# PEER layer: the first half of v's columns by dense products of streamed tiles instead of gathered rows

## The chip, the core and the metric

One core of one Trainium2 chip runs the whole program. The metric is the device time of one launch in microseconds (us). Three runs of the kernel before took 3404.91, 3401.13 and 3404.21 us: median 3404.21 us.

## What is computed

Two transformer blocks over 256 tokens of width 2048, all in fp32. The change touches only the last layer, PEER. Each token chooses 16 experts for each of 8 heads out of 16384 (two lists of 128 sub-keys, so expert = 128·i + j); each expert is one row of the table `u` and one of the table `v`:

```python
s = einsum('thpc,hpnc->thpn', q, sub_keys)          # q = hb @ w_query
top_s, top_i = top_k(s, 16)
cand_s = top_s[:, :, 0, :, None] + top_s[:, :, 1, None, :]
cand_i = top_i[:, :, 0, :, None] * 128 + top_i[:, :, 1, None, :]
best_s, best_j = top_k(cand_s, 16); idx = cand_i at best_j
g = softmax(best_s)
a = gelu(einsum('thkd,td->thk', u[idx], hb))
out = h + einsum('thk,thkd->td', g * a, v[idx])
```

So every token has 128 slots (8 heads x 16), each with a row of `u` for a dot product with the token's `hb`, and a row of `v` that is added to `h` with the coefficient g·a.

## The kernel before, in words

The 256 tokens lie in two tiles of 128 partitions, so one slot of one tile is one gather: an indirect DMA of GpSimd that fetches 128 rows of 8 KB, one for each token, 1 MB in all. There are 2 x 128 such slots and two tables: 512 gathers.

Everything up to the `query` product is a chain of weight-streaming products (SyncE loads 512 KB tiles, ScalarE and GpSimd split them into two parts, TensorE multiplies) and stays as it is. During `query` the sub-key scores become ready four heads' lists at a time (`s_sc`), and VectorE picks the experts: `choose(t, c)` serves two heads of one tile, 32 slots, and raises `s_ix0`; a gather of these slots waits for it.

Then the work goes by half tiles of 64 slots (`hx` 0 to 3), u before v:

- GpSimd issues all gathers in order (`gather`, L728, the issue itself is L736) into 16 row buffers in eight pairs. A pair is filled again when its reader has raised `rows_used[n]`.
- VectorE forms the 64 dot products (`dot_products`, L1924, one pass over 2048 elements each, L1932), then `coefs` (gates and GELU), then adds half of the v rows to `h`: `weigh_rows`, L1955, one multiply-add over 2048 elements each (L1962).
- TensorE adds the other half of the v rows: a diagonal matrix of the coefficients (made by ScalarE, L1297) times the row buffer, four fp32 products of 512 columns a row (L2586), summed in PSUM and added to `h` by `add_sums` (L1973).
- Between the v rows of one half tile, VectorE chooses the experts of the next one (two calls of `choose`, L1883 to L1921).

```python
for hx in range(2 * TILES):
    dot_products(hx)
    coefs(hx)
    for i in range(ROUNDS):
        weigh_rows(hx, i)
        if i < 2 and hx + 1 < 2 * TILES: ... choose(t, c)
```

Each fp32 product is recorded as two MATMUL instructions.

## Time and profile before

| | |
|---|---|
| three runs | 3404.91, 3401.13, 3404.21 us (median 3404.21) |
| profiled execution, span first to last instruction | 3402.5 us, 1.7 us under that median |
| first dot product of the PEER layer | 2134.3 us after the span's start |
| busy over the span: TensorE, VectorE, ScalarE, GpSimd | 2507.2, 1781.8, 1081.7, 2364.1 us |
| bytes read from HBM | 860.24 MB, of which 536.97 MB on GpSimd's queue |

The profiled execution is one execution, with a span of its own; the page gives no other time for it, so a sum of durations from its rows is set against 3402.5 us and the 1.7 us are added at the end. The page's second part cuts the span into 40 slices of 85 us: from the 25th slice on the DMA line shows 9 in every slice, at 427 GB/s. Before that it shows 3 to 7. All that the change touches lies in this last third. Busy times are sums over instructions; waiting and DMA-issuing of SyncE are not in them.

### The profile page before, as it was taken

To read this page: it belongs to the slowest core of one execution; us is meant where nothing else is said; L and a number is where in the kernel's file an instruction comes from. 1 tells how busy PE (TensorE), PEld (TensorE's weight loads), DVE (VectorE), ACT (ScalarE), POOL (GpSimd) and SP (SyncE) were. 2 spreads that over 40 slices of the span, in tenths; PEclk is the share of its full clock that TensorE was granted. 3 is DMA by queue.
4 is the path that set the end of the run, shared out by engine and by line. 5 is a ranking of instruction groups with operands and counts; after the bars stand their busy time and mean duration, and the time that the engine had idled before them with its cause. 6 is when DMAs were issued, how large, how long until landed. Compare 5 with 4: busy or idle time off the path is not lost.

```text
span 3402.5 us, 42238 instructions
## 1 busy us (share of the span) xinstructions
PE 2507.2 (74%) x15833; PEld 1974.7 (58%) x15833; DVE 1781.8 (52%) x2456; ACT 1081.7 (32%) x2108; POOL 2364.1 (69%) x1677
## 2 busy tenths in 40 slices
PE   7999996989999999989999899108503730571077
PEld 5777885779988998889988679103201310230032
DVE  4375656242200223220412446997797879778954
ACT  6444424464444444454546554000000100000000
POOL 7400316859999999987866579886687578568853
PEclk9999997999999999999999999559856965796589
DMA  5684300546655665555544346999999999999998
GB/s 180 206 237 145 105 3 26 185 123 183 185 191 187 183 183 185 187 153 161 161 131 125 117 164 206 396 427 427 427 428 427 427 427 427 428 426 427 427 427 344
DMA packets 241376, 868.10 MB, mean 255 GB/s; under 512 B 18940, under 2 KB 21484, under 8 KB 174886
## 3 DMA queue, kind: packets, MB, share of 16 engines
q0 software_dynamic: 73776, 536.97, 37.5%
q1 hardware_dynamic: 163414, 316.11, 30.6%
q10 hardware_dynamic: 4016, 12.75, 1.3%
q8 instruction: 106, 1.74, 0.2%
...
HBM read 860.24 MB, written 2.10 MB: 253 GB/s over the span
## 4 chain that ended last, share of the span: by engine, by line
PE 50%; POOL 19%; DMA 11%; DVE 7%; issue 4%; ACT 1%; DVEq 0%; ACTq 0%; POOLq 0%; SPq 0%
PE acc L2022 20%; PE acc L2032 19%; DMA zone<-in_peer_v,zone 10%; POOL lasting L736 10%; POOL zone L736 9%; PE acc L2028 3%; PE acc L2160 3%; PE acc L2586 2%; POOL w_lo L616 1%; DVE lasting L1962 1%; DMA lasting<-in_peer_u,zone 1%; PE acc L2475 1%; DVE zone L1568 0%; PE acc L2069 0%; DVE x_lo L1697 0%
## 5 line engine op out<-in xcount | busy, mean ns | idle before, releaser
L616 POOL TENSOR_TENSOR w_lo<-lasting,w_hi 128x512 fp32r<-128x512 f32 x1024 | 1372.4, 1359 | 276.0 <-ACT w_hi L785 257.3
L785 ACT ACTIVATE w_hi<-lasting 128x512 fp32r<-128x512 f32 (+1 forms) x1184 | 741.3, 631 | 903.6 <-PE acc L2022 457.0
L2586 PE MATMUL acc<-zone,lasting 128*128 128x512 f32 x512 | 256.3, 655 | 694.3 <-ACT lasting L1297 643.4
L2586 PEld LDWEIGHTS acc<-zone,lasting 128*128 128x128 f32 x512 | 105.2, 210 | 841.6 <-ACT lasting L1297 505.2
L2032 PE MATMUL acc<-x_hi,w_hi 128*128 128x256 f32 (+1 forms) x1856 | 305.5, 286 | 11.5 <-DVE x_lo L1697 4.3
L736 POOL DMA_INDIRECT zone<-in_peer_v,zone x128 | 192.2, 1502 | 165.6 <-DVE lasting L1962 73.6
L1932 DVE CUSTOM_DVE_ANT_0 zone<-zone 128x2048 f32<-128x2048 f32 x128 | 293.4, 2292 | 21.9 <-DMA zone<-in_peer_u,zone 7.1
L1932 DVE CUSTOM_DVE_ANT_0 zone<-lasting,zone 128x2048 f32<-128x2048 f32 x128 | 293.5, 2293 | 21.0 <-DMA lasting<-in_peer_u,zone 8.6
L2032 PE MATMUL acc<-x_lo,w_hi 128*128 128x256 f32 (+1 forms) x1856 | 298.6, 283 | 0.0
L2032 PE MATMUL acc<-x_hi,w_lo 128*128 128x256 f32 (+1 forms) x1856 | 298.3, 283 | 0.0
L2586 PE MATMUL acc<-lasting 128*128 128x512 f32 x512 | 247.8, 635 | 64.9 <-DMA zone<-in_peer_v,zone 38.2
L736 POOL DMA_INDIRECT lasting<-in_peer_u,zone x128 | 248.5, 1942 | 58.4 <-issue 36.9
L736 POOL DMA_INDIRECT zone<-in_peer_u,zone x128 | 256.7, 2005 | 42.7 <-issue 37.8
L2032 PEld LDWEIGHTS acc<-x_hi,w_hi 128*128 128x128 f32 x1856 | 255.0, 189 | 19.1 <-issue 7.7
L2032 PEld LDWEIGHTS acc<-x_lo,w_hi 128*128 128x128 f32 x1856 | 255.3, 189 | 0.0
L2032 PEld LDWEIGHTS acc<-x_hi,w_lo 128*128 128x128 f32 x1856 | 254.4, 189 | 0.0
L736 POOL DMA_INDIRECT lasting<-in_peer_v,zone x128 | 199.5, 1558 | 72.7 <-issue 35.6
L1289 ACT ACTIVATE zone<-zone 128x64 f32<-128x64 f32 x4 | 1.0, 256 | 744.7 <-DVEq L1936 744.7
L2022 PE MATMUL acc<-w_hi,x_hi 128*128 128x512 f32 (+1 forms) x672 | 216.0, 403 | 19.5 <-DVE w_lo L1379 8.8
L2586 PEld LDWEIGHTS acc<-lasting 128*128 128x128 f32 x512 | 101.3, 203 | 209.4 <-issue 196.3
L2022 PE MATMUL acc<-w_hi,x_lo 128*128 128x512 f32 (+1 forms) x672 | 211.1, 396 | 0.0
L2022 PE MATMUL acc<-w_lo,x_hi 128*128 128x512 f32 (+1 forms) x672 | 209.6, 393 | 0.0
...
## 6 DMA issues: line engine op xcount, KB each, us to landing
...
lasting<-in_w_up SPq DMA_DIRECT2D x128, 512.0 KB, 3.8
lasting<-in_w_down SPq DMA_DIRECT2D x128, 512.0 KB, 3.6
...
```

The lines of the kernel that those rows point to most:

```text
L616: pool.tensor_tensor(w_lo[:, k, 0:width], ring[:, slot, s % SLOT_SLABS, 0:width], w_hi[:, k, 0:width].bitcast(FP32), ALU.subtract).then_in ...
L736: pool.indirect_dma_start(out=rows_buf[2 * n + k], out_offset=None, in_=A[table][0], in_offset=bass.IndirectOffsetOnAxis(ap=experts[:, hx ...
L785: act.activation(w_hi[:, s % PARTS, 0:width], ring[:, slot, s % SLOT_SLABS, 0:width], ACT.Copy).then_inc(hi_ready, 1)
L1289: act.activation(part, part, ACT.Gelu).then_inc(s_gelu, 1)
L1932: last = dve.tensor_tensor_reduce(out=junk, in0=rows_buf[2 * n + k], in1=hb[:, t], scale=1.0, scalar=0.0, op0=ALU.mult, op1=ALU.add, accum ...
L1962: last = STT(h[:, t], rows_buf[2 * n + k], coef[:, t, slot:slot + 1], h[:, t], ALU.mult, ALU.add)
L2022: last = pe.matmul(bank(banks[t])[:, 0:width], xp[:, s, g.lo + t * P:g.lo + (t + 1) * P], wp[:, k, 0:width], **kw)
L2028: last = pe.matmul(bank(banks[f // 2])[:, f % 2 * SEQ:(f % 2 + 1) * SEQ], wp[:, k, f * P:(f + 1) * P], xp[:, s, g.lo:g.hi], skip_group_che ...
L2032: last = pe.matmul(bank(banks[f])[:, 0:g.hi - g.lo], wp[:, k, f * P:(f + 1) * P], xp[:, s, g.lo:g.hi], **kw)
L2160: return pe.matmul(out, lhsT, rhs, start=start, stop=stop, skip_group_check=check)
L2475: last = pe.matmul(two_out(m), probT2[0:size, m % 2, n * P:(n + 1) * P], v, start=n == 0, stop=n == t + 1)
L2586: last = pe.matmul(bank(4 * t + c), diag[:, n // 2, k], rows_buf[2 * n + k][:, c * CHUNK:(c + 1) * CHUNK], start=hx % 2 == 0 and i == 0 an ...
```

## The change

`u` stays as it is: 256 gathers of 1 MB, but all in one sequence, with 16 buffers at first, then 14 for the rest of tile 0 and 7 for tile 1 (`FIRST_TILE`, `SECOND_TILE`). `v` is cut into two halves of 1024 columns.

- **Columns 1024 to 2047** are gathered as half rows of 4 KB (512 KB a gather), 256 of them, into 4 buffers. The first 72 slots of tile 0 (`V_EARLY`) are gathered in turn with u rows 80 to 151 and go to TensorE by diagonals, two products each. The other 184 come behind the last u row and are added by VectorE, one pass over 1024 elements each.
- **Columns 0 to 1023** are no longer gathered. The whole half table, 128 tiles of 128 rows by 4 KB, is streamed by SyncE and multiplied by a dense matrix of coefficients (128 experts x 128 tokens for each tile of v). 47 tiles are read twice, once for each token tile: 36 of them (`ALONE_BEFORE`) while tile 1's u rows are still going, 11 (`ALONE_BESIDE`) while tile 1's matrix is built, then 47 for tile 1; the other 81 are read once for both. That is 175 loads of 512 KB and 2·(47 + 47) + 4·81 = 512 products of 512 columns.
- **The dense matrix** is built in 64 groups of 4 tokens from one-hot rows: 4 products of 128 columns, read out by ScalarE. ScalarE makes the one-hots of tile 0, VectorE those of tile 1, after its last dot product.
- `choose(1, 0)` is now done before the first dot product, the other five after dots 32, 56, 140, 168 and 198; `coefs` after 66, 129, 220 and 255.

```diff
+        U_SPOTS = [base + 4096, base + 6144, half_rows_at, half_rows_at + D, free_row_at] + [n * D for n in range(4)]
+        U_SPOTS += [X0 + n * D for n in range(4)] + [C_AT + TILES * P * N_KEYS // 2, base, base + D]
+        U_SPOTS += [scores_at, scores_at + D, hb_at]
+        u_rows = [at(spot, D) for spot in U_SPOTS]
+        FIRST_TILE, SECOND_TILE = (5, 7, 8, 13, 4, 6, 0, 1, 9, 10, 11, 12, 14, 15), (5, 7, 8, 13, 4, 16, 18)
+        U_SLOTS = TILES * P
+        U_BUF = [q if q < 16 else FIRST_TILE[(q - 16) % 14] if q < P else SECOND_TILE[(q - P) % 7] for q in range(U_SLOTS)]
+        U_SEM = [b if b < 16 else b - 7 for b in U_BUF]
...
+        half_rows = [at(half_rows_at + n * HALF_D, HALF_D) for n in range(4)]
+        V_EARLY = 72
+        V_AFTER = {80 + k: k for k in range(V_EARLY)}
+        CHOICES = [(0, 0), (0, 1), (1, 0), (0, 2), (0, 3), (1, 1), (1, 2), (1, 3)]
+        CHOSEN = {choice: n + 1 for n, choice in enumerate(CHOICES)}
+        CHOOSE_AFTER = dict(zip((32, 56, 140, 168, 198), CHOICES[3:]))
+        COEFS_AFTER = {66: 0, 129: 1, 220: 2, 255: 3}
...
+        V_SPOTS = [X0, 0, HALF_D, 2 * D, 5 * HALF_D, 3 * D, 7 * HALF_D]
+        ALONE_BEFORE, ALONE_BESIDE = 36, 11
+        ALONE = ALONE_BEFORE + ALONE_BESIDE
+        V_LOADS = [(i, (0,)) for i in range(ALONE)] + [(i, (1,)) for i in range(ALONE)] + [(i, (0, 1)) for i in range(ALONE, N_KEYS)]
+        spot_of = lambda n: (n - ALONE_BEFORE) % len(V_SPOTS)
+        v_tile = lambda n: half_rows[n % 4] if n < ALONE_BEFORE else at(V_SPOTS[spot_of(n)], HALF_D)
...
+            for n, (i, tiles) in enumerate(V_LOADS):
+                if n == 0:
+                    sp.wait_ge(s_wpe, V_EARLY)
+                if n == ALONE_BEFORE:
+                    sp.wait_ge(s_dot, 2 * TILES)
+                if 4 <= n < ALONE_BEFORE:
+                    sp.wait_ge(slab_used, v_used(n - 4))
+                elif n >= ALONE_BEFORE + len(V_SPOTS):
+                    sp.wait_ge(slab_used, v_used(n - len(V_SPOTS)))
+                if n >= 4:
+                    sp.wait_ge(*v_landed(n - 4))
+                sp.dma_start(v_tile(n), A["peer_v_2"][0][i * P:(i + 1) * P, 0:HALF_D]).then_inc(v_landed(n)[0], 16)
...
+            def gather_u(q):
+                t, j, b = q // P, q % P, U_BUF[q]
+                if j % 32 == 0:
+                    pool.wait_ge(s_ix0, CHOSEN[t, j // 32])
+                if U_USE[q]:
+                    pool.wait_ge(s_dotted, U_BEFORE[q] + 1)
...
+            def gather_v(q):
+                t, j, b = q // P, q % P, q % 4
+                if q >= V_EARLY + 4:
+                    pool.wait_ge(s_wdve, q - 4 - V_EARLY + 1)
+                elif q >= V_EARLY:
+                    pool.wait_ge(slab_used, v_used(ALONE_BEFORE - 4 + q - V_EARLY))
+                elif q >= 4:
+                    pool.wait_ge(s_wpe, q - 4 + 1)
+                else:
+                    pool.wait_ge(s_dotted, 4)
...
+            for q in range(7, U_SLOTS):
+                if q == 13:
+                    pool.wait_ge(s_sp, 4)
+                gather_u(q)
+                if q in V_AFTER:
+                    gather_v(V_AFTER[q])
+            for q in range(V_EARLY, U_SLOTS):
+                gather_v(q)
...
+            def one_hots(g):
+                if g >= 2:
+                    act.wait_ge(s_dense, g - 1)
+                for n in range(4):
+                    s_ = 4 * g + n
+                    for k in range(2):
+                        last = act.activation(hot_of(g, k)[:, n], key_no, ACT.Abs, scale=-1.0, bias=keysT[:, k, s_:s_ + 1])
+                step(last)
+                step(act.activation(one_hot[:, g % 2], one_hot[:, g % 2], ACT.Relu, scale=-1.0, bias=1.0))
+                for n in range(4):
+                    s_ = 4 * g + n
+                    last = act.activation(hot_of(g, 1)[:, n], hot_of(g, 1)[:, n], ACT.Copy, scale=coefT[:, 0, s_:s_ + 1])
+                last.then_inc(s_hot, 1)
...
+            def one_hots(g):
+                dve.wait_ge(s_dense, g - 1)
+                for n in range(4):
+                    s_ = 4 * (g - GROUPS // TILES) + n
+                    TS(hot_of(g, 0)[:, n], key_no, keysT[:, 2, s_:s_ + 1], None, ALU.is_equal)
+                    last = TS(hot_of(g, 1)[:, n], key_no, keysT[:, 3, s_:s_ + 1], coefT[:, 1, s_:s_ + 1], ALU.is_equal, ALU.mult)
+                last.then_inc(s_hot, 1)
...
+            for q in range(U_SLOTS):
+                dot_product(q)
+                if q % HALF_ROWS == HALF_ROWS - 1:
+                    dve.nop().then_inc(s_dot, 1)
+                if q in CHOOSE_AFTER:
+                    t, c = CHOOSE_AFTER[q]
+                    if t == 0:
+                        dve.wait_ge(s_sc, c + 1)
+                    choose(t, c)
+                    if c == 3:
+                        split_experts(t)
+                if q in COEFS_AFTER:
+                    coefs(COEFS_AFTER[q])
+            dve.wait_ge(s_keysR, 2)
+            dve.wait_ge(s_coefR, 2)
+            for g in range(GROUPS // TILES, GROUPS):
+                one_hots(g)
+            dve.wait_ge(s_wpe, V_EARLY)
             for c in range(2):
-                dve.wait_ge(s_sc, c + 1)
-                choose(0, c)
-            dve.wait_ge(lo_ready, G["query"].slab(0, 3, SLABS - 1) + 1)
-            for hx in range(2 * TILES):
-                dot_products(hx)
-                coefs(hx)
-                for i in range(ROUNDS):
-                    weigh_rows(hx, i)
-                    if i < 2 and hx + 1 < 2 * TILES:
-                        t, c = (hx + 1) // 2, (hx + 1) % 2 * 2 + i
-                        if t == 0:
-                            dve.wait_ge(s_sc, c + 1)
-                        choose(t, c)
-                    if i == 2 and hx == 2:
-                        add_sums(0)
-            add_sums(1)
+                add_bank(0, 2 + c, 4 + c)
+                dve.drain()
+            for q in range(V_EARLY, U_SLOTS):
+                weigh_half_row(q)
...
+            def v_product(n):
+                i, tiles = V_LOADS[n]
+                pe.wait_ge(*v_landed(n))
+                for t in tiles:
+                    for c in range(2):
+                        last = pe.matmul(bank(2 * t + c), dense[t][:, i], v_tile(n)[:, c * CHUNK:(c + 1) * CHUNK],
+                                         start=i == 0, stop=i == N_KEYS - 1)
+                last.then_inc(slab_used, 1)
...
+            for q in range(V_EARLY):
+                weigh_half_row(q)
+            turn_keys(0)
+            turn_coefs(0)
+            for g in range(GROUPS // TILES):
+                dense_group(g)
+            pe.wait_ge(s_denseR, GROUPS // TILES)
+            for n in range(ALONE_BEFORE):
+                v_product(n)
+            turn_keys(1)
+            turn_coefs(1)
+            for g in range(GROUPS // TILES, GROUPS):
+                dense_group(g)
+                if g % 3 == 2 and (g - GROUPS // TILES) // 3 < ALONE_BESIDE:
+                    v_product(ALONE_BEFORE + (g - GROUPS // TILES) // 3)
+            pe.wait_ge(s_denseR, GROUPS)
+            for n in range(ALONE, len(V_LOADS)):
+                v_product(n)
```

The order of instructions shows it at three places. In the rows, `u_row_dotted` is raised by a dot product, `half_row_weighed_pe` and `half_row_weighed_dve` by the engine that has read a half row.

GpSimd, in the middle of tile 0's u rows, before:

```order
L736 DMA zone<-in_peer_u,zone 128x2048 [waits rows_used1]
L736 DMA zone<-in_peer_u,zone 128x2048
L736 DMA zone<-in_peer_u,zone 128x2048 [waits rows_used2]
L736 DMA lasting<-in_peer_u,zone 128x2048
L736 DMA lasting<-in_peer_u,zone 128x2048 [waits rows_used3]
L736 DMA lasting<-in_peer_u,zone 128x2048
```

and now, from the half row behind u row 82 on:

```order
L820 DMA zone<-in_peer_v,lasting 128x1024 [waits u_row_dotted]
L802 DMA lasting<-in_peer_u,lasting 128x2048 [waits u_row_dotted]
L820 DMA zone<-in_peer_v,lasting 128x1024 [waits u_row_dotted]
L802 DMA zone<-in_peer_u,lasting 128x2048 [waits u_row_dotted]
L820 DMA zone<-in_peer_v,lasting 128x1024 [waits half_row_weighed_pe]
L802 DMA zone<-in_peer_u,lasting 128x2048 [waits u_row_dotted]
L820 DMA zone<-in_peer_v,lasting 128x1024 [waits half_row_weighed_pe]
L802 DMA lasting<-in_peer_u,lasting 128x2048 [waits u_row_dotted]
```

A second gather (`in_peer_v`, 128x1024) stands between every two u gathers; from the fifth on it waits for TensorE to have used the half row four before it. At the end of GpSimd's program, now:

```order
L802 DMA zone<-in_peer_u,lasting 128x2048 [waits experts_ready,u_row_dotted]
L802 DMA zone<-in_peer_u,lasting 128x2048 [waits dots_ready,u_row_dotted]
L802 DMA lasting<-in_peer_u,lasting 128x2048 [waits u_row_dotted] x2
L820 DMA zone<-in_peer_v,lasting 128x1024 [waits slab_used] x4
L820 DMA zone<-in_peer_v,lasting 128x1024 [waits half_row_weighed_dve] x180
```

The last 184 half rows stand behind the last u row. The first 4 wait for the buffers that v tiles used, the others for VectorE.

VectorE, behind the coefficients of a half tile, before:

```order
L1952 TENSOR_TENSOR zone<-zone 128x64 [waits gelu_done,vector_step]
L1962 SCALAR_TENSOR_TENSOR lasting<-zone,lasting 128x2048 [waits vector_step,rows_full1]
L1962 SCALAR_TENSOR_TENSOR lasting<-zone,lasting 128x2048
L1962 SCALAR_TENSOR_TENSOR lasting<-lasting,zone 128x2048 [waits rows_full3]
L1962 SCALAR_TENSOR_TENSOR lasting<-lasting,zone 128x2048
L1962 SCALAR_TENSOR_TENSOR lasting<-lasting,zone 128x2048 [waits rows_full5]
```

and behind those of the last one, the end of the one-hots and what follows, now:

```order
L2097 TENSOR_SCALAR lasting<-lasting 128x128
L2096 TENSOR_SCALAR lasting<-lasting 128x128
L2097 TENSOR_SCALAR lasting<-lasting 128x128
L2096 TENSOR_SCALAR lasting<-lasting 128x128
L2097 TENSOR_SCALAR lasting<-lasting 128x128
L2109 TENSOR_TENSOR lasting<-acc,lasting 128x512 [waits half_row_weighed_pe]
L2109 TENSOR_TENSOR lasting<-acc,lasting 128x512
L2104 SCALAR_TENSOR_TENSOR lasting<-zone,lasting 128x1024 [waits half_row_full0]
L2104 SCALAR_TENSOR_TENSOR lasting<-zone,lasting 128x1024 [waits half_row_full1]
```

No half row of the last 184 is added before the last one-hot of tile 1 is made. TensorE's products behind tile 1's matrix wait likewise for all of it.

## Rows read from the trace of the kernel before

**Rows 1.** Stretches: length; PE, PEld, DVE, ACT, POOL busy us; granted clock, DMA share, GB/s
```profile
2150.00:2200.00 50.00, 0.00 (x0) 0.00 (x0) 47.16 (x42) 0.00 (x0) 43.91 (x21) 0.50 1.01 424
...
2500.00:2600.00 100.00, 0.00 (x0) 0.00 (x0) 93.00 (x81) 0.00 (x0) 87.50 (x42) 0.50 1.01 427
2600.00:2700.00 100.00, 77.26 (x156) 32.22 (x157) 74.56 (x143) 10.37 (x29) 51.08 (x38) 0.89 1.01 427
...
3300.00:3402.00 102.00, 76.55 (x159) 31.37 (x157) 49.51 (x24) 4.16 (x12) 34.47 (x27) 0.93 0.86 360
```

**Rows 2.** The page's third part: DMA queue: packets, MB, share
```profile
q0 software_dynamic: 73776, 536.97, 37.5%
```

**Rows 3.** Groups of instructions by line, 2150 to 3402 us
```profile
L1932 DVE CUSTOM_DVE_ANT_0 zone<-lasting,zone 128x2048 f32<-128x2048 f32 x127 | 291.2, 2293 | 20.9 <-DMA lasting<-in_peer_u,zone 8.6 <-DMA zone<-in_peer_u,zone 0.8 <-issue 0.5
...
L2586 PE MATMUL acc<-zone,lasting 128*128 128x512 f32 x512 | 256.3, 655 | 694.3 <-ACT lasting L1297 643.4 <-DMA lasting<-in_peer_v,zone 25.8 <-DMA zone<-in_peer_v,zone 22.3
...
L1962 DVE SCALAR_TENSOR_TENSOR lasting<-zone,lasting 128x2048 f32<-128x2048 f32 x64 | 150.5, 2351 | 104.5 <-DMA zone<-in_peer_v,zone 101.4 <-issue 0.4 <-DVE zone L1921 0.2
```

**Rows 4.** VectorE's timeline, 2103 to 2200 us: the first dot products
```profile
2134.32 2.29 DVE L1932 CUSTOM_DVE_ANT_0 zone<-zone 128x2048 f32<-128x2048 f32 x1
...
2136.73 2.29 DVE L1932 CUSTOM_DVE_ANT_0 zone<-zone 128x2048 f32<-128x2048 f32 x1
```

**Rows 5.** GpSimd's timeline, 2284 to 2292 us
```profile
2285.89 2.13 POOL L736 DMA_INDIRECT lasting<-in_peer_v,zone  x1 [0.30 <-issue]
2288.32 2.11 POOL L736 DMA_INDIRECT lasting<-in_peer_v,zone  x1 [0.30 <-issue]
2290.73 0.95 POOL L736 DMA_INDIRECT lasting<-in_peer_v,zone  x1 [0.30 <-issue]
```

**Rows 6.** VectorE's timeline, same stretch
```profile
2284.91 2.29 DVE L1932 CUSTOM_DVE_ANT_0 zone<-zone 128x2048 f32<-128x2048 f32 x1
...
2287.32 2.29 DVE L1932 CUSTOM_DVE_ANT_0 zone<-zone 128x2048 f32<-128x2048 f32 x1
...
2289.76 0.22 DVE L1942 TENSOR_REDUCE zone<-zone 128x4 f32<-128x64 f32 x1
...
2292.00 2.35 DVE L1962 SCALAR_TENSOR_TENSOR lasting<-zone,lasting 128x2048 f32<-128x2048 f32 x1 [1.29 <-DMA zone<-in_peer_v,zone]
```

**Rows 7.** VectorE's timeline around a later choice, its first row and the next work
```profile
2366.52 0.30 DVE L1883 MAX8 zone<-zone 128x8 f32<-128x128 f32 x1
...
2384.93 4.78 DVE L1962 SCALAR_TENSOR_TENSOR lasting<-zone,lasting 128x2048 f32<-128x2048 f32 x2
```

**Rows 8.** DMA, 170 to 176 us, 512 KB loads in 4 KB packets
```profile
GB/s 369 300 369 341 355 300 246 246 191 218 382 382 410 355 410 410 437 355 410 437 437 437 437 410 410 437 410 382 437 410 437 437 355 437 328 464 287 314 314 355
...
q1 hardware_dynamic: 652, 2.21, 101.1%
```

**Rows 9.** All engines, 3370 to 3403 us: products at full clock, and the end
```profile
3377.49 7.11 PE L2586 MATMUL acc<-lasting 128*128 128x512 f32 x16 [1.30 <-DMA lasting<-in_peer_v,zone]
...
3397.05 2.48 DVE L1973 TENSOR_TENSOR lasting<-acc,lasting 128x512 f32<-128x512 f32 x4 [0.26 <-issue]
3397.77 2.12 SPq L588 DMA_DIRECT2D out_x<-lasting  x4
```

**Rows 10.** ScalarE's timeline, 2100 to 2360 us: 128x1024, then eight of 128x128
```profile
2137.95 1.02 ACT L1276 ACTIVATE zone<-acc 128x1024 f32<-128x1024 f32 x1 [2.20 <-issue]
...
2290.80 2.45 ACT L1297 ACTIVATE lasting<-lasting,zone 128x128 f32<-128x128 f32 x8 [0.84 <-DVEq L1953]
```

**Rows 11.** VectorE's timeline, 1950 to 2106 us: four of 128x128
```profile
1967.22 1.12 DVE L1335 SCALAR_TENSOR_TENSOR x_lo<-acc,lasting,x_hi 128x128 fp32r<-128x128 f32 x4 [0.89 <-ACT x_hi L867]
```

**Rows 12.** TensorE's timeline, 1945 to 1958 us: fp32 products of 128 columns
```profile
1945.11 1.12 PE L2475 MATMUL acc<-zone 16*128 16x128 f32 x6
```

**Rows 13.** DMA queues, 2105 to 2119 us: both at once
```profile
q1 hardware_dynamic: 1112, 2.15, 45.8%
q0 software_dynamic: 288, 2.10, 40.4%
```

More of the change, by code:

```diff
@@ L404, in build @@
         following = dict(zip(list(G)[:-1], list(G)[1:]))
+        TURNS = sum(g.turns * g.bodies for g in G.values())
         tile_full = [sem(f"tile_full{i}") for i in range(SLOTS)]
@@ L741, in _ @@
[L741 to L742 removed]
+            def gather_u(q):
[4 more added lines that the diff above has]
+                    pool.wait_ge(s_dotted, U_BEFORE[q] + 1)
+                if b == 16:
+                    pool.wait_ge(s_ix0, CHOSEN[0, 3])
+                elif b == 18:
+                    pool.wait_ge(s_dot, 2)
+                pool.indirect_dma_start(
+                    out=u_rows[b], out_offset=None, in_=A["peer_u_2"][0],
+                    in_offset=bass.IndirectOffsetOnAxis(ap=experts[:, t, j:j + 1], axis=0)
+                ).then_inc(u_full[U_SEM[q]], 16)
@@ new lines, in _ @@
+            exp_gates(0)
+            gelu_dots(0)
+            exp_gates(1)
+            act.wait_ge(s_coefs, 1)
+            for q in range(48):
+                diagonal(q)
+            gelu_dots(1)
+            for q in range(48, V_EARLY):
+                if q == P // 2:
+                    act.wait_ge(s_coefs, 2)
+                diagonal(q)
+            exp_gates(2)
+            read_keys(0)
+            read_coefs(0)
+            for g in range(GROUPS // TILES):
+                one_hots(g)
+                if g:
+                    read_dense(g - 1)
@@ new lines, in turn_coefs, with dense_group @@
+            def turn_coefs(t):
+                pe.wait_ge(s_coefs, 2 * t + 2)
+                if t:
+                    pe.wait_ge(s_denseR, GROUPS // TILES)
+                pe.transpose(bank(7)[:, 0:P], coef[:, t], ident).then_inc(s_coefT, 1)
+            def dense_group(g):
+                pe.wait_ge(s_hot, g + 1)
+                if g >= 2:
+                    pe.wait_ge(s_denseR, g - 1)
+                for n in range(4):
+                    last = pe.matmul(bank(6 + g % 2)[:, n * P:(n + 1) * P], hot_of(g, 1)[:, n], hot_of(g, 0)[:, n], start=True, stop=True)
+                last.then_inc(s_dense, 1)
```

252 lines of the change are left out of this document (141 added, 111 removed).

## The prediction

> **What bounds the kernel now.** I read the busy times and the 40 slices first, then cut the last third into stretches. From 2150 us on the DMA engines are 101% busy at 427 GB/s, whichever engine works beside them, and only the last stretch falls to 0.86 [rows 1]. TensorE is idle half of the time there; it may be slow for nothing. What moves is GpSimd's queue of gathers, 536.97 MB [rows 2], 512 times 1.049 MB; at 427 GB/s one takes **2.46 us**, 512 take 1257 us. So the PEER stage is bound by bytes, and the change cuts bytes: u 256 x 1.049 = 268.4 MB, half rows 256 x 0.524 = 134.2 MB, streamed tiles 175 x 0.524 = 91.8 MB, together 494.4 MB.
>
> But other engines stand close behind. A dot product takes 2.29 us and they start every 2.42 us [rows 3, 4]: 256 of them are 620 us against 629 us of u rows. And GpSimd issues one gather every 2.43 us beside them, each recorded as 2.11 to 2.13 us; the first one issued beside the short operations after the last dot takes 0.95 us [rows 5]. Its issue at 2285.89 ends at 2288.02, 0.8 us after the end at 2287.20 of the dot that began at 2284.91 [rows 5, 6]. I read this as a lock: while VectorE reads two operands, **a gather is held until that dot ends; so one gather per dot**, else one per 0.95 + 0.30 = 1.25 us. Before, with one gather per dot, that cost nothing.
>
> The Trainium skill (SBUF — State Buffer, "Who interferes with whom") says that a VectorE instruction with two SBUF inputs contends only with a GpSimd instruction that reads SBUF, and it infers that a tensor_tensor does not hold up descriptor generation. The rows show that the indirect gather is held (2.11 against 0.95 us). By the inference, pairs of stage 2 would cost the DMA's time and the sum would be 37 us smaller; that is part of the third rival.
>
> **The change, stage by stage.** Up to 2134.3 us, where the first dot product starts now [rows 4], only `choose(1, 0)` is new, ahead of the dots. A choice takes from 2366.52 to 2384.93 = **18.4 us** [rows 7].
>
> *Half rows and tiles.* Their packets are 4 KB. The only stretch with such loads moved 2.21 MB in 6 us at 101.1%, 364 GB/s, with a dip in it; its even slices show 410 [rows 8]. Bounds: 364 GB/s (1.44 us for 512 KB) and the 427 of the 8 KB rows (1.23). I take 410, **1.28 us**, nearest to the undisturbed slices.
>
> *Stage 1, dots 0 to 65* (GpSimd is then 14 rows ahead, at row 80). VectorE: one choice, 66 dots at 2.42, two choices, coefficients 1.8 (2289.76 to 2292.00 with its wait [rows 6]): 18.4 + 159.7 + 36.8 + 1.8 = 217 us. The DMA needs 75 x 2.46 = 184 us (5 rows came during `query`), so it idles 33 us: buffers are full. VectorE's choices, before under the v rows, are now in its way. Bounds: 184 (the DMA's) and 222 (dots at 2.46, the pace of the queue, and a wait or two).
>
> *Stage 2, 72 pairs of a u row and a half row.* DMA: 2.46 + 1.28 = 3.74 us a pair, 269 us. Lock: two gathers, two dots, 4.84 us, 348 us. VectorE gets one u row per pair, so it waits; after a dot the u gather takes 0.8 us, 0.3 later the half row's begins, free only if no dot has started in these 1.1 us. At 3.74 a pair the mean gap is 1.3 us: barely enough, often missed. I take the middle, 4.25: **306 us**. TensorE's part of a half row, 4 instructions of 7.11 / 16 = 0.444 us [rows 9], 1.78 us, and ScalarE's diagonal (0.31) are hidden in it; without this cover they would add nothing until a pair fell below 1.8.
>
> *Stage 3, u rows 152 to 255.* 104 x 2.46 = 256 us and 36 tiles by SyncE, 46 us: 302. Two choices fall here with only seven buffers: 17.2 us of rows against a choice of 18.4, a dot of 2.4 and some 3 of issue and landing before the first refill moves. 0 to 25 us each; I take 15, since tiles fill some: **332**. Beside it ScalarE makes tile 0's one-hots: eight of 128x128 2.45 us, one of 128x1024 1.02, four more 1.23, reading out 512 columns about 0.6 [rows 10], waits between them some 0.9, so 6.2 us a group, 198 us for 32. VectorE's third `coefs`, after dot 220, waits for the GELU that ScalarE does only then; dot 220 is reached about 68 x 2.46 + 30 + 8 = 205 us after the start of stage 3. Cost nothing, but by a hair.
>
> *Stage 4, tile 1's matrix.* Coefficients, turning them: 5 us. Then 32 groups: VectorE 8 operations of 128x128 at 1.12 / 4 = 0.28 [rows 11], 2.24 us a group, 72 us; TensorE 8 instructions at 1.12 / 6 = 0.19 [rows 12], 48 us, and 11 tiles of 1.78, 68. The larger: **77 us** (bounds 55 and 100; with the engines' hand-offs hidden, or not). The half rows wait for VectorE, the tiles for seven buffers: 22 transfers, 28 us, the DMA idles 49.
>
> *Stage 5, 47 tiles for tile 1, 81 for both, 180 half rows.* The 7 loaded tiles take TensorE 12 us. Two queues full at once get about equal shares, 2.15 and 2.10 MB [rows 13]: a tile then comes every 2.56 us, 40 of them in 102 us. Then TensorE needs 8 x 0.444 = 3.56 us a tile, 288 us, while the DMA has 216 transfers, 276 us: TensorE is the bound at the end. Together **403 us**; the DMA alone would need 301 x 1.28 = 385. VectorE's half pass, 2351 / 2 ns [rows 3], 180 x 1.3 = 234 us, and GpSimd's issues, 1.3 us each, are below both. The clock: at 77% busy TensorE was granted 0.89 on the mean, at nothing 0.50 [rows 1]; busy throughout it should stay at 2.4 GHz (0.444 us is that level).
>
> *End.* Four additions and the stores as now, from 3397.05 to 3402.5 [rows 9]: 6 us.
>
> Sum: 2134.3 + 217 + 306 + 332 + 77 + 403 + 6 = 3475.3 us of span; + 1.7 us to the median: **3477 us**, 2.1% slower. In a word: 77 us fewer of transfer (1257 against 629 + 431 x 1.28 = 1180), but some 160 us in which the queues run empty (33 + 37 + 30 + 49 + 18), where there were next to none.
>
> **Rivals.**
> 1. *ScalarE is late.* If a group takes over 6.4 us, dot 221 waits, and with it GpSimd (seven buffers). At 7.3 us a group 32 x 1.1 = 35 us, less 7 of slack = 28: 3505. For it: a strided read of PSUM and hand-offs that no row shows. 0.18.
> 2. *4 KB packets at 364 GB/s.* 431 transfers at 0.16 more, all but a few on the path: + 65, 3542. For it the mean of [rows 8], against it its slices. 0.13.
> 3. *The queues stay fed* (the other side). The mechanism is in stages 2, 3 and 5: if the gaps between dots do let two gathers through and a choice is covered by seven buffers and tiles, then 217 + 269 + 302 + 60 + 385 + 6 = 1239, 3375, 0.9% faster. It decides when the idle time falls below about 90 us. For it: the DMA never starved in the trace. Against it: stage 1 and stage 4 alone idle 80. 0.09.
> 4. *TensorE becomes the bound outright.* At the lower clock (granted 0.50, 1.2 GHz) a product would take twice the time, stage 5 some 600 us and the whole 3670. No row shows that clock at full work. 0.02.
>
> **The numbers.** Forecast 0.55 (3435 to 3500), rivals 0.18, 0.13, 0.09, 0.02; 0.03 that part of rival 3 brings it within 0.2%, about what a measurement of this kernel can tell from no change. The range reaches from stage 2 at the DMA's price and 25 us less in stages 3 and 4 (3415) to rival 2 (3550). Faster 0.09, same 0.03, slower 0.88.
>
> **What would show it.** Dot products from about 2153 us with rows 0 to 65 done by 2351; in the next 300 us DMA shares of 0.85 to 0.95, GpSimd's gathers at 2.1 us beside dots; dips at three choices; the last dot near 2990; then 75 us with a share of 0.35; TensorE busy to the end, its last product at 3470. It is wrong if stage 2 runs at 3.74 a pair, if a 4 KB transfer takes other than 1.28 us, or if dot 221 waits for ScalarE.

## The result, and the profile after

The changed kernel takes **3480.96 us** (median of 4 runs, 3471.67 to 3484.39) against 3404.51 us for the kernel before on the same chip (4 runs). The ratio is 1.0225, 95% interval 1.021 to 1.024: slower by 2.2%, 4.0 us from the forecast of 3477. The profiled execution took 3479.03 us with a span of 3477.3 us.

The page of the changed kernel, in parts: busy times, the two DMA queues, and the groups of the new work (instructions, busy us, mean ns, idle time ahead of them and what ended it).

```profile
PE 2728.6 (78%) x16639; PEld 2096.5 (60%) x16639; DVE 1782.7 (51%) x2790; ACT 1249.6 (36%) x2534; POOL 2224.8 (64%) x1677
...
q1 hardware_dynamic: 188614, 407.87, 37.6%
q0 software_dynamic: 73776, 402.75, 28.8%
...
L820 POOL DMA_INDIRECT zone<-in_peer_v,lasting x256 | 280.7, 1096 | 322.2 <-DVE lasting L2104 287.6
...
L2768 PE MATMUL acc<-lasting,dense 128*128 128x512 f32 x880 | 391.4, 599 | 20.5 <-DMA lasting<-in_peer_v 19.8
...
L2104 DVE SCALAR_TENSOR_TENSOR lasting<-zone,lasting 128x1024 f32<-128x1024 f32 x184 | 236.4, 1285 | 178.8 <-DMA zone<-in_peer_v,lasting 177.3
```

GpSimd's queue carries 402.75 MB where it carried 536.97 [rows 2]: u 268.4 and half rows 134.2. VectorE's total is what it was (1781.8 before): its 128 full passes over v rows have become 184 half passes and the one-hots. The last group shows that VectorE waits for half rows (177.3 us) three quarters as long as it works on them (236.4), and GpSimd waits 287.6 us for VectorE to free their buffers. 74 us of these are the wait for the one-hots of tile 1 ahead of the fifth late half row; the rest belongs together with VectorE's 177.3, as the end of the kernel shows below.

Stretches that answer to [rows 1], cut by the stages of the prediction (length; PE, PEld, DVE, ACT, POOL busy us; granted clock, DMA share, GB/s):

```profile
2150.00:2350.00 200.00, 0.00 (x0) 0.00 (x0) 188.25 (x264) 1.79 (x3) 126.49 (x63) 0.50 0.82 335
2350.00:2650.00 300.00, 160.59 (x288) 54.34 (x289) 215.91 (x243) 31.22 (x76) 245.88 (x148) 0.89 0.98 392
2650.00:2988.00 338.00, 140.90 (x406) 83.23 (x404) 276.17 (x345) 168.11 (x455) 184.99 (x105) 0.70 0.92 382
2988.00:3056.00 68.00, 54.90 (x302) 40.52 (x302) 61.53 (x259) 19.40 (x33) 0.00 (x0) 0.93 0.42 134
3056.00:3100.00 44.00, 38.08 (x83) 14.97 (x84) 21.83 (x17) 0.00 (x0) 18.15 (x18) 1.00 0.97 380
3100.00:3150.00 50.00, 39.74 (x81) 13.55 (x80) 25.70 (x21) 0.00 (x0) 18.95 (x21) 1.00 1.03 420
3150.00:3200.00 50.00, 46.41 (x105) 19.16 (x104) 25.68 (x20) 0.00 (x0) 18.56 (x20) 1.00 1.03 419
3200.00:3400.00 200.00, 200.00 (x467) 88.55 (x467) 115.63 (x90) 0.00 (x0) 92.14 (x91) 1.00 1.01 388
3400.00:3477.00 77.00, 44.62 (x104) 19.40 (x103) 48.72 (x40) 0.00 (x0) 36.28 (x33) 0.81 0.86 315
```

Read the DMA share of each line as what it leaves empty: 200 x 0.18 = 36 us, 6, 27, 39, then next to nothing until 3400, and 11 at the end: some 120 us, where the kernel before left 14 in its last 102 us and none before.

The shares alone do not close the account, because a queue that is thinly fed can show a full share at a lower rate: from 3200 to 3400 us the share is 1.01 at 388 GB/s, just before it is 1.03 at 419. So count by the rate. Against the 427 GB/s of the kernel before, the first line moved 200 x 335 / 427 = 157 us worth of bytes and lost 43 us; the others lost 25, 36, 47, then 7 in the three short ones, 18 and 20. That is 195 us in all, where the kernel before lost 16, in its last 102 us. Fewer bytes save 104 us over the same stretch (528 MB from 2150 us on before, 483 now). 195 - 16 - 104 = 75 us is the growth of the span, from 3402.5 to 3477.3.

The dips inside the third line are two choices of VectorE, after dots 168 and 198, from a finer cut:

```profile
2300.00:2350.00 50.00, 0.00 (x0) 0.00 (x0) 46.66 (x93) 1.79 (x3) 26.21 (x13) 0.50 0.70 280
2350.00:2400.00 50.00, 21.87 (x32) 7.16 (x32) 46.74 (x45) 4.49 (x12) 43.73 (x21) 0.70 0.94 351
2450.00:2500.00 50.00, 25.75 (x53) 9.11 (x54) 31.60 (x27) 5.39 (x14) 41.78 (x28) 1.00 1.02 425
2600.00:2650.00 50.00, 27.00 (x48) 9.36 (x49) 43.90 (x87) 4.75 (x10) 34.63 (x21) 0.90 0.91 355
2700.00:2750.00 50.00, 19.01 (x73) 16.36 (x74) 46.91 (x88) 49.34 (x133) 27.02 (x14) 0.50 0.75 307
2800.00:2850.00 50.00, 28.33 (x68) 14.54 (x68) 45.31 (x64) 20.01 (x52) 29.80 (x14) 0.74 0.66 266
2900.00:2950.00 50.00, 26.86 (x56) 9.11 (x55) 31.47 (x29) 0.38 (x1) 12.21 (x13) 1.00 1.02 425
```

The line of 2450 and the last one are a mix of u rows with half rows, and of u rows with streamed tiles: 425 GB/s, where u rows alone had 427. A transfer of 512 KB in 4 KB packets so takes 0.524 MB / 425 GB/s = 1.23 us beside u rows, and 1.25 at the 420 GB/s of 3100 to 3150 us, where nothing but 4 KB packets moves.

**What ended last.** TensorE's last row, and VectorE's last ones:

```profile
3424.72 19.90 PE L2768 MATMUL acc<-lasting,dense 128*128 128x512 f32 x46
```

```profile
3468.51 1.28 DVE L2104 SCALAR_TENSOR_TENSOR lasting<-zone,lasting 128x1024 f32<-128x1024 f32 x1 [0.51 <-DMA zone<-in_peer_v,lasting]
3469.89 2.48 DVE L2109 TENSOR_TENSOR lasting<-acc,lasting 128x512 f32<-128x512 f32 x4
```

TensorE is done at 3444.6 us; the half rows go on for 25 us more. The chain that ended last, in order of time (start, us, what), says why:

```profile
3182.84 1.30 DVE lasting L2104
3184.14 0.26 issue
3184.40 8.41 DMA zone<-in_peer_v,lasting
3192.81 0.02 issue
3192.83 1.30 DVE lasting L2104
3194.13 0.26 issue
3194.39 8.12 DMA zone<-in_peer_v,lasting
```

It is a ring: a pass frees a buffer, its next half row is issued and lands 8.4 us later, the pass over it takes 1.3, in all 10.0 us for one turn of four buffers, 2.5 us a half row. Over stage 5 the 179 gathers from 3056.26 to 3463.41 us come every 2.27 us. Neither VectorE (115.63 of 200 us busy from 3200 on) nor GpSimd (92.14) is full in that ring. In the turn shown here the DMA is: it moves 419 GB/s, and part of the 8.4 us seems to be queueing beside the streamed tiles: with the tiles through, from 3444.29 to 3463.41 us, the last ten half rows come every 1.9 us. From 3200 us on it moves 388 GB/s, so there the four buffers hold the half rows back while it has room.

### The profile page after: what moved, and what is told of

Read it like the earlier page. It is cut to its first block, busy times and chain, and to the rows that moved or that the text cites. A ratio compares the mean times of both kernels' runs of the same rounds, so it can differ in the third digit from the quotient of the medians.

```text
span 3477.3 us, 45110 instructions
## 1 busy us (share of the span) xinstructions
PE 2728.6 (78%) x16639; PEld 2096.5 (60%) x16639; DVE 1782.7 (51%) x2790; ACT 1249.6 (36%) x2534; POOL 2224.8 (64%) x1677
## 3 DMA queue, kind: packets, MB, share of 16 engines
q0 software_dynamic: 73776, 402.75, 28.8%
## 4 chain that ended last, share of the span: by engine, by line
PE 48%; DVE 17%; DMA 17%; POOL 6%; issue 3%; ACT 1%; DVEq 0%; ACTq 0%; POOLq 0%
PE acc L2172 19%; PE acc L2182 18%; DMA zone<-in_peer_v,lasting 12%; DVE zone L2071 7%; DMA lasting<-in_peer_u,lasting 4%; PE acc L2178 3%; PE acc L2310 2%; POOL zone L802 2%; POOL zone L820 2%; POOL lasting L802 2%; DVE lasting L2104 2%; PE acc L2733 1%; PE acc L2625 1%; DMA zone<-in_peer_u,lasting 1%; PE acc L2750 1%
## 5 line engine op out<-in xcount | busy, mean ns | idle before, releaser
L820 POOL DMA_INDIRECT zone<-in_peer_v,lasting x256 | 280.7, 1096 | 322.2 <-DVE lasting L2104 287.6
L2733 PE MATMUL acc<-zone,lasting 128*128 128x512 f32 x288 | 160.9, 686 | 356.5 <-DMA zone<-in_peer_v,lasting 356.0
L2768 PE MATMUL acc<-lasting,dense 128*128 128x512 f32 x880 | 391.4, 599 | 20.5 <-DMA lasting<-in_peer_v 19.8
L802 POOL DMA_INDIRECT zone<-in_peer_u,lasting x128 | 239.2, 1869 | 146.9 <-DVE zone L2071 112.3
L2733 PEld LDWEIGHTS acc<-zone,lasting 128*128 128x128 f32 x288 | 54.2, 209 | 462.6 <-issue 449.0
L2071 DVE CUSTOM_DVE_ANT_0 zone<-lasting,zone 128x2048 f32<-128x2048 f32 x128 | 293.4, 2292 | 73.6 <-DMA lasting<-in_peer_u,lasting 61.6
L2104 DVE SCALAR_TENSOR_TENSOR lasting<-zone,lasting 128x1024 f32<-128x1024 f32 x184 | 236.4, 1285 | 178.8 <-DMA zone<-in_peer_v,lasting 177.3
L802 POOL DMA_INDIRECT lasting<-in_peer_u,lasting x128 | 237.6, 1856 | 117.1 <-DVE zone L2071 83.2
L2768 PEld LDWEIGHTS acc<-lasting,dense 128*128 128x128 f32 x880 | 163.8, 190 | 238.9 <-issue 175.1
L2172 PE MATMUL acc<-w_hi,hid_lo 128*128 128x512 f32 x640 | 199.6, 401 | 0.0
```

The lines of the kernel that those rows point to most:

```text
L802: pool.indirect_dma_start(out=u_rows[b], out_offset=None, in_=A["peer_u_2"][0], in_offset=bass.IndirectOffsetOnAxis(ap=experts[:, t, j:j + ...
L820: pool.indirect_dma_start(out=half_rows[b], out_offset=None, in_=v_halves, in_offset=bass.IndirectOffsetOnAxis(ap=half_rows_no[:, t, j:j + ...
L2071: dve.tensor_tensor_reduce(out=junk, in0=u_rows[b], in1=hb[:, t], scale=1.0, scalar=0.0, op0=ALU.mult, op1=ALU.add, accum_out=dots[:, t, j ...
L2104: STT(h[:, t, HALF_D:], half_rows[b], coef[:, t, j:j + 1], h[:, t, HALF_D:], ALU.mult, ALU.add).then_inc(s_wdve, 1)
L2172: last = pe.matmul(bank(banks[t])[:, 0:width], xp[:, s, g.lo + t * P:g.lo + (t + 1) * P], wp[:, k, 0:width], **kw)
L2733: last = pe.matmul(bank(4 + c), diag[:, q % 4], half_rows[q % 4][:, c * CHUNK:(c + 1) * CHUNK], start=q == 0, stop=q == V_EARLY - 1)
```

## The experiments

Each ran on one chip together with the kernel before, whose median differs a little from chip to chip (3400.3 to 3403.0 us), so the ratios are what is compared: 1.0225 for the change as it stands. One hundredth is 34 us.

**e1. Tile 1's choices left out.** Tile 1 takes tile 0's rows:

```diff
             def choose(t, c):
+                if t:
...
+                    dve.tensor_copy(half_rows_no[:, 1, js], half_rows_no[:, 0, js])
+                    dve.tensor_copy(experts[:, 1, js], experts[:, 0, js]).then_inc(s_ix0, 1)
+                    dve.wait_ge(s_ix0, CHOSEN[t, c])
+                    return
```

> The four choices of tile 1 are left out: its slots take the rows that tile 0 chose (two short copies each), so the output is another. Theory (the time went where VectorE's choices leave the queues empty): choose(1,0), ahead of the first dot product, is worth its whole 18 us, since stage 1 is VectorE's; the one after dot 140 about 5 us, those after dots 168 and 198 about 12 and 17 us by the DMA shares of 0.75 and 0.66 there. Together some 52 us, less 2 to 4 for the copies: 3430 to 3435 us. Rival (the choices are hidden anyway and the time is that of bytes and of TensorE's products): 3475 to 3481.

3423.88 us, ratio 1.0059 (1.0041 to 1.0078): 1.66 hundredths, 56 us less, a little more than the 46 to 51 that 3430 to 3435 would be. The six runs spread over 24 us (3409.57 to 3433.84), more than those of any other kernel here. The dips of 0.75 and 0.66 are gone (1.01 and 1.02 in the same stretches). The theory holds: four choices of 18 us cost 56 us of the whole.

**e2. The same choices among the pairs**, where the rows of one pair are 3.7 us apart and VectorE needs 2.4:

```diff
-        CHOICES = [(0, 0), (0, 1), (1, 0), (0, 2), (0, 3), (1, 1), (1, 2), (1, 3)]
+        CHOICES = [(0, 0), (0, 1), (0, 2), (0, 3), (1, 0), (1, 1), (1, 2), (1, 3)]
-        CHOOSE_AFTER = dict(zip((32, 56, 140, 168, 198), CHOICES[3:]))
+        CHOOSE_AFTER = dict(zip((32, 56, 80, 98, 116, 134), CHOICES[2:]))
...
-            for t, c in CHOICES[:3]:
+            for t, c in CHOICES[:2]:
```

> All four choices of tile 1 are made among the pairs, after dots 80, 98, 116 and 134, where 14 row buffers are in flight and VectorE waits for data. Theory: a choice of 18.4 us is covered there by up to 14 rows of 2.46 us in the queue; the gain is nearly that of leaving them out, 40 to 52 us: 3430 to 3440, and the DMA share between 2350 and 2650 us stays at 0.9 or more. Rival (VectorE has no room there: the lock on gathers and 4.0 us a pair were its limit too): each costs 10 us or more among the pairs, so 3455 or later, with dips of the DMA share at each choice.

3441.24 us, ratio 1.0118 (1.01 to 1.0136): 36 us less, just short of the 40 to 52 that were expected.

```profile
2550.00:2600.00 50.00, 28.73 (x52) 9.73 (x50) 39.44 (x89) 5.22 (x13) 33.26 (x24) 0.91 0.94 369
2700.00:2750.00 50.00, 19.82 (x77) 17.16 (x78) 46.98 (x41) 49.39 (x135) 43.90 (x21) 0.50 1.01 427
2800.00:2850.00 50.00, 29.11 (x68) 13.79 (x68) 37.92 (x39) 14.05 (x37) 30.36 (x18) 0.82 1.01 424
```

The same 73 us of work cost 20 us among the pairs and 56 where the change had put them. The 72 pairs take 295 us here (2338.03 to 2633.14) and 277 with the choices left out (2344.91 to 2621.85): the 18 us between them are most of these 20.

**e3. Six buffers for the late half rows**, the two new ones in the place of the one-hots:

```diff
-        half_rows = [at(half_rows_at + n * HALF_D, HALF_D) for n in range(4)]
+        half_rows = [at(half_rows_at + n * HALF_D, HALF_D) for n in range(4)] + [at(D, HALF_D), at(D + HALF_D, HALF_D)]
+        V_BUF = [q % 4 if q < V_EARLY else (q - V_EARLY) % 6 for q in range(TILES * P)]
...
-                if q >= V_EARLY + 4:
-                    pool.wait_ge(s_wdve, q - 4 - V_EARLY + 1)
+                if q >= V_EARLY + 6:
+                    pool.wait_ge(s_wdve, q - 6 - V_EARLY + 1)
+                elif q >= V_EARLY + 4:
+                    pool.wait_ge(s_dense, GROUPS)
```

> The last 184 half rows get six buffers in place of four. Theory as predicted (TensorE is the bound at the end): 3476 to 3484, no change beyond noise. Rival, as the trace of the change reads (TensorE's last product ends at 3444.6 us, the half rows go on to 3469 at 2.3 us each, four buffers against a round trip of 9.2 us): they come at up to 1.5 times the pace, end before TensorE, and the time is TensorE's end and 6 us, 3455 to 3465; TensorE itself ends 0 to 12 us later, as the tiles get a smaller share of the DMA in their first 100 us.

3451.23 us, ratio 1.0146 (1.0126 to 1.0165): 27 us less. VectorE's last rows now show it waiting for TensorE's last product:

```profile
3437.60 5.42 DVE L2107 SCALAR_TENSOR_TENSOR lasting<-zone,lasting 128x1024 f32<-128x1024 f32 x4
3446.07 2.48 DVE L2112 TENSOR_TENSOR lasting<-acc,lasting 128x512 f32<-128x512 f32 x4 [3.05 <-PE acc L2771]
```

TensorE ends at 3446.0, 1.4 us later than with four buffers, and from 3200 to 3400 us the DMA moves 418 GB/s in place of 388. So the prediction's "TensorE is the bound at the end" is true of this kernel and was not of the changed one.

**e4. 24 tiles alone instead of 36** ahead of tile 1's matrix:

```diff
-        ALONE_BEFORE, ALONE_BESIDE = 36, 11
+        ALONE_BEFORE, ALONE_BESIDE = 24, 11
```

> 24 tiles instead of 36 are loaded and multiplied alone before tile 1's matrix: 12 loads of 512 KB less, 15 us of transfer less in front of the last dot product, and 12 tiles more to be done for both, 21 us more for TensorE behind it. Theory as predicted (TensorE is the bound at the end): 3484 to 3490. Rival (the round trip of the half rows' four buffers sets the end): the end moves with the last dot product, 3464 to 3468, while TensorE ends some 6 us later than at 36, near 3451.

3460.24 us, ratio 1.0168 (1.0146 to 1.019): 19 us less. More work for TensorE behind the last dot product and yet an earlier end:

```profile
3450.32 4.04 DVE L2104 SCALAR_TENSOR_TENSOR lasting<-zone,lasting 128x1024 f32<-128x1024 f32 x3 [0.87 <-DMA zone<-in_peer_v,lasting]
3454.46 2.48 DVE L2109 TENSOR_TENSOR lasting<-acc,lasting 128x512 f32<-128x512 f32 x4
```

The half rows still end last. TensorE's last product ends at 3437.9, 7 us earlier: it was given 21 us more, but it started 18 us sooner, as 12 transfers less stand ahead of the last dot product, and behind the matrix it idles 14 us in place of 21 (it was busy 39.74 of 50 us in the row of 3100 above). The expected end of TensorE, near 3451, was too late for that reason. Both tests refute the last step of the prediction.

**e5. Short half rows.** The early half rows are 128 columns wide, so that the other 896 of each are left out; one run, for its trace:

```diff
+            v_bits = A["peer_v_2"][0].rearrange("e (c d) -> (e c) d", c=16)
...
-                    out=half_rows[b], out_offset=None, in_=v_halves,
+                    out=half_rows[b] if q >= V_EARLY else half_rows[b][:, 0:P], out_offset=None, in_=v_halves if q >= V_EARLY else v_bits,
```

> The 72 early half rows are gathered 128 columns wide instead of 1024 (other rows of the table, so the output is another): in stage 2 only the u rows load the DMA, and every u row still has a second gather beside it. Theory (a gather is held until the dot product that runs ends): GpSimd sets the pace, 4.84 us a pair while dots run without a gap, and not under about 3.4 us (a dot of 2.29, 0.8 until the held gather ends, 0.3 to the next) once VectorE waits; DMA share 0.6 to 0.75, 72 pairs in 245 to 348 us. Rival (no lock, as tensor_tensor would not hold descriptor generation): the pairs run at the DMA's 2.5 us, share 0.95 or more, 72 in 180 us, and GpSimd's gathers there are 1 us long.

3480.79 us, the same as with full half rows within what runs differ by, with an eighth of their bytes; the 72 pairs take 292 us against 288. GpSimd's timeline in it:

```profile
2501.14 0.96 POOL L821 DMA_INDIRECT zone<-in_peer_v,lasting  x1 [0.30 <-issue]
2502.41 2.13 POOL L802 DMA_INDIRECT zone<-in_peer_u,lasting  x1 [0.30 <-issue]
2504.84 0.96 POOL L821 DMA_INDIRECT zone<-in_peer_v,lasting  x1 [0.30 <-issue]
2506.11 2.50 POOL L802 DMA_INDIRECT zone<-in_peer_u,lasting  x1 [0.31 <-issue]
```

and its stretch:

```profile
2450.00:2600.00 150.00, 89.36 (x154) 30.00 (x155) 90.06 (x81) 16.35 (x40) 126.23 (x79) 0.88 0.85 287
```

The DMA share is 0.85, so bytes do not set this pace: 1.049 + 0.066 MB at 287 GB/s is 3.9 us a pair. GpSimd does, with one held gather and one free one: 2.2 + 0.3 + 0.96 + 0.3 = 3.8 us; 126.23 us busy and 79 gaps of 0.3 us fill its 150.

The Trainium skill (SBUF — State Buffer, "Who interferes with whom") infers that a tensor_tensor, the plain VectorE operation with two SBUF inputs, does not hold up descriptor generation. For an indirect gather the traces disagree. Beside a dot product it takes 2.1 to 2.5 us, against 0.96 us. And beside a tensor_tensor of 0.69 us over 128x512, which began at 2129.53 us in the changed kernel, the gather of 2129.77 took 1.27 us and ended 0.8 us after that operation, as the held ones do after a dot product.

The share that I had expected, 0.6 to 0.75, was too low: the second gather of a pair nearly always finds the gap.

With the full half rows the same rhythm stands, and the DMA's 3.70 us a pair lies beside it:

```profile
2501.71 0.95 POOL L820 DMA_INDIRECT zone<-in_peer_v,lasting  x1 [0.30 <-PE acc L2733]
2502.96 2.20 POOL L802 DMA_INDIRECT zone<-in_peer_u,lasting  x1 [0.30 <-issue]
2505.46 0.94 POOL L820 DMA_INDIRECT zone<-in_peer_v,lasting  x1 [0.30 <-PE acc L2733]
```

**e6. Half of the one-hots.** For every second group of tile 1 VectorE makes one comparison of 128x128 instead of eight operations; the rest of these groups is left out:

```diff
                 dve.wait_ge(s_dense, g - 1)
+                if g % 2:
+                    TS(hot_of(g, 0)[:, 0], key_no, keysT[:, 2, 4 * (g - 32):4 * (g - 32) + 1], None, ALU.is_equal).then_inc(s_hot, 1)
+                    return
                 for n in range(4):
```

> Of tile 1's 32 groups VectorE makes the one-hots of every second one only and a single 128x128 comparison for the others (the output is another). Theory (stage 4 is VectorE's 1.8 us a group): 1.0 us a group on the mean, stage 4 is 36 to 42 us instead of 67, and the whole moves with it, 3450 to 3457 us. Rival (TensorE's groups, its 11 tiles and ScalarE's reading set stage 4's pace): no change, 3476 to 3484.

3473.58 us, ratio 1.0204 (1.0186 to 1.0222): 7 us less, not 24 to 31, and the interval overlaps that of the change as it stands (1.021 to 1.024). The theory, that stage 4 shrinks with VectorE's operations, falls. VectorE's waits from 2995 to 3045 us (us in total, times, longest):

```profile
DVE lasting L2099 <- PE acc L2753: 14.9, 14, 1.5
DVE lasting L2095 <- PE acc L2753: 5.6, 5, 2.7
```

Against 4.7 us in the changed kernel: much of what VectorE no longer works, it waits. Its one-hots have two buffers, and TensorE puts a tile's product of 1.9 us between its groups; that this is the reason is read from the trace and was not tested by itself. Stage 4 (first group to first product behind the matrix) shrinks from 65 to 59 us. So VectorE is busy 61.53 of the 68 us as the kernel stands, but a floor some 6 us lower stands behind it.

**e7. The choices among the pairs and the six buffers.**

> The choices among the pairs and the six half-row buffers together. Where both theories hold, the last dot product comes at 2926 us as with the first alone, TensorE's last product near 3403 us as there, and the half rows no longer end behind it: 3406 to 3413 us, 0.1 to 0.3% above the kernel before on this chip. Rival (TensorE loses what the half rows gain, or the half rows still end last): 3420 or more.

3412.59 us, ratio 1.003 (1.0019 to 1.004): 66 us less than the change, and e2 and e3 alone gave 36 and 27. They add up (63 us), as they act at different places.

**e8. Later choices still.** The choice (0, 3) moves from behind dot 56 to behind dot 78, out of stage 1; `exp_gates(1)` goes behind the first 48 diagonals on ScalarE:

```diff
-        CHOOSE_AFTER = dict(zip((32, 56, 80, 98, 116, 134), CHOICES[2:]))
+        CHOOSE_AFTER = dict(zip((32, 78, 95, 112, 129, 146), CHOICES[2:]))
...
-            exp_gates(1)
             act.wait_ge(s_coefs, 1)
             for q in range(48):
                 diagonal(q)
+            exp_gates(1)
```

> As the run before, and the choice of heads 6 and 7 of tile 0 is made after dot 78 instead of 56, those of tile 1 after 95, 112, 129 and 146. Theory: stage 1 then holds one choice, VectorE 180 us against the DMA's 184, so some 12 to 15 us of the empty queues at 2300 to 2350 us go, and five choices fit among the pairs (72 x 2.42 + 5 x 18.4 = 266 us against 267 of transfer): 3394 to 3404 us. Rival (that stretch is full: VectorE is late and the last choice meets seven buffers): 3408 to 3420, with a DMA share under 0.9 at 2500 to 2650 us.

3394.06 us, ratio 0.9979 (0.997 to 0.9988): 17 us less than e7, and 0.2% below the kernel before.

```profile
2130.00:2311.00 181.00, 0.93 (x9) 0.74 (x7) 170.18 (x200) 4.29 (x6) 145.72 (x74) 0.51 0.99 413
2311.00:2621.00 310.00, 168.57 (x291) 57.05 (x291) 275.13 (x486) 34.12 (x83) 236.53 (x146) 0.85 0.97 382
2621.00:2925.00 304.00, 143.90 (x402) 83.93 (x402) 250.21 (x224) 166.58 (x451) 190.43 (x106) 0.70 1.01 421
2925.00:2992.00 67.00, 53.92 (x298) 39.73 (x299) 60.85 (x261) 18.81 (x32) 0.00 (x0) 0.93 0.42 135
```

By the shares stages 1 to 3 now leave 2 + 9 + 0 us of the DMA empty, against 36 + 6 + 27; by the rate they lose 6 + 33 + 4 us against 43 + 25 + 36. Stage 4's 39 us (46 by the rate) are untouched, and the largest loss that is left.

**e9. Wide one-hots.** On top of e8, one comparison of two broadcast operands over 128x512 in place of four over 128x128:

```diff
-                    TS(hot_of(g, 0)[:, n], key_no, keysT[:, 2, s_:s_ + 1], None, ALU.is_equal)
+                TT(hot_of(g, 0), key_no.unsqueeze(1).to_broadcast([P, 4, P]), keysT[:, 2, s4:s4 + 4].unsqueeze(2).to_broadcast([P, 4, P]), ALU.is_equal)
```

> As the last run (late choices, six buffers), and the four column one-hots of a group of tile 1 come from one comparison over 128x512 of two broadcast operands in place of four over 128x128. Theory (stage 4 is VectorE's operations): 4 x 0.225 = 0.9 us become about 0.6, so 0.3 us a group and up to 9 us of stage 4 go: 3385 to 3390. Rival (what halving the one-hots showed: behind VectorE stand the hand-offs over two buffers with a tile's product between the groups): 0 to 5 us, 3389 to 3394, and with an operation of two operands longer than 0.9 us a loss of as much a group.

3394.12 us, ratio 0.9968 (0.9956 to 0.9981). The interval overlaps that of e8, so a gain is not shown. In its trace the wide comparison holds VectorE for 0.60 us until the next operation starts; the four that it replaces took 0.20 each, 0.8 and not the 0.9 of my estimate, so at most 0.2 us a group, 6 us in all, were to be had. From the first group to the first product behind the matrix it is 61.8 us, after 64.6 in e8.

**e10. 44 tiles alone** on top of e8:

```diff
-        ALONE_BEFORE, ALONE_BESIDE = 36, 11
+        ALONE_BEFORE, ALONE_BESIDE = 44, 11
```

> As the run with late choices and six buffers, with 44 tiles instead of 36 multiplied alone before tile 1's matrix: 8 loads more, 10 us more of transfer ahead of the last dot product, and 14 us less of TensorE's work behind it. If TensorE alone is the bound of stage 5 there: 4 us less, 3390. If the DMA is as near (its share is 1.03 up to 3300 us, and the half rows end 3 us ahead of TensorE): no gain or up to 8 us more, 3394 to 3402.

3405.29 us, ratio 1.0011 (1.0002 to 1.002): 11 us more, a little above the 0 to 8 that were expected and about the price of the eight transfers (10 us). The half rows end last again (3402.2), TensorE at 3396.2.

**e11 and e12. 28 and 20 tiles alone** on top of e9 (of e12, e11 has 28 in the same place):

```diff
-        ALONE_BEFORE, ALONE_BESIDE = 36, 11
+        ALONE_BEFORE, ALONE_BESIDE = 20, 11
```

> The kernel with late choices, six buffers and wide one-hots, 28 tiles alone before tile 1's matrix instead of 36: 8 transfers less (10 us), 14 us more of TensorE's work behind the last dot product. 44 tiles had cost 11 us, so the DMA holds both ends. If it still does at 28: 8 to 10 us less, 3384 to 3388. If TensorE takes over: its idle time of some 20 us at 3000 to 3200 us shrinks by what it is given, and the end stays within 4 us, 3390 to 3398.

> The same with 20 tiles alone: 16 transfers less (20 us) and 28 us more for TensorE than with 36. Past its 20 us of idle time TensorE must be the bound: TensorE never idle behind tile 1's matrix, and no faster than with 28, 3386 to 3400. If the DMA were the only bound, 16 to 20 us less than with 36: 3374 to 3378.

3388.91 us, ratio 0.996 (0.9947 to 0.9973), and 3385.73 us, ratio 0.9957 (0.9944 to 0.997). The first lies just past the 3384 to 3388 that were expected if the DMA held the end, the second just below 3386 to 3400, what was expected if TensorE did. The two are not told apart. Nor is either shown to be faster than e9, on which both are built (0.9956 to 0.9981); e12 lies under e8, their intervals just touching at 0.997. Both are faster than the kernel before. With 20 the half rows no longer end last, and TensorE does:

```profile
3378.27 2.48 DVE L2113 TENSOR_TENSOR lasting<-acc,lasting 128x512 f32<-128x512 f32 x4 [18.93 <-PE acc L2772]
```

VectorE waits 18.9 us for it at the end; here TensorE's products set the end.

## Why the prediction came out right, and where it did not

| | predicted | measured |
|---|---|---|
| first dot product | 2152.7 | 2150.2 |
| stage 1 ends (row 80 is issued) | 2351 | 2352.5 |
| stage 2, 72 pairs | 306 | 288 |
| stage 3 | 332 | 346 |
| stage 4 | 77 | 69 |
| stage 5 | 403 | 414 |
| end | 6 | 7 |

- **What bounds it.** That choices in VectorE's order starve the queues was the heart of the forecast. The dips stand where they were put, 12 and 17 us for the two with seven buffers (15 each taken), and e1, e2 and e8 show cause and cure. The 160 us of empty queues were the stages' time less that of the transfers. Measured in the same way it is (3477.3 - 2134.3) less some 1165 = 178 us, more than forecast; 120 of them show as a share below 1, the others as a lower rate.
- **4 KB packets** (1.28 us). Measured 1.23 beside u rows and 1.25 by themselves, near the bound on the good side. This took 431 x 0.03 to 0.05 = 13 to 22 us out of the sum; rival 2 (364 GB/s) is dead.
- **Stage 2** (4.25 us a pair). Measured 4.0 on the mean, 3.7 when settled. The lock is there, and in the first 50 us, while VectorE works through the 14 rows ahead without a gap (46.74 of 50 us busy), it costs its full price: 21 gathers, 4.8 us a pair. After that the middle was a guess and too high: GpSimd's rhythm of one held and one free gather is 3.8 us (e5), next to the DMA's 3.70. That could have been worked out from [rows 5]: 2.11 + 0.30 + 0.95 + 0.30 = 3.66 us. The sum gave this stage no choice, though the one after dot 140 falls into it; with tile 1's choices left out the pairs take 277 us (e1).
- **Stage 3** (332). The dips were right. The 14 us more are for the most part a term that the sum lacked: from the issue of the last u row (2971) to the end of its dot product (2987) are 16 us. It hid the error of stage 2.
- **ScalarE, "nothing, but by a hair".** A group took (2820.3 - 2650.6) / 32 = 5.3 us instead of 6.2; dot 221 started 3.7 us after dot 220, with no wait for it. ScalarE had read out its last group 50 us before that dot product: rival 1 was far off.
- **Stage 4** (77 us). The operations come every 0.225 us on the mean instead of 0.28. That VectorE sets the length holds; that halving its work would halve the stage did not (e6).
- **Stage 5, "TensorE is the bound at the end", is the step that failed.** TensorE took 389 us from its first product, not 403, and was done 25 us before the half rows. I had set 234 us of passes and 1.3 us of issue against 403 us and called them below it. The size of each was right; what was missing is the ring of four buffers with 8.4 us of flight (e3, e4). It cost 27 us (e3), and that the stage came out 11 us from the forecast is luck: TensorE was faster than forecast and the ring slower.
- **Rival 3** (the queues stay fed, 3375) described what e12 comes near to, 3386; for the change as written its condition did not hold.
- **The signs that it named.** Two of its three signs of being wrong came in part: stage 2 settled at 3.7 us a pair, and a 4 KB transfer takes less than 1.28 us. The third, dot 221 waiting for ScalarE, did not. Shares of 0.85 to 0.95 were forecast for stage 2, and it shows 1.02 once settled; the last product was forecast at 3470 us and ended at 3444.6.

So the sign, and the size of the part that VectorE's order costs, were argued rightly; the closeness of the total, 4 us, came from errors that cancel: -18, +14, -8 and +11 us in stages 2 to 5.
